# Prompt attention scores: split operands in one tile against whole fp32 operands in two row tiles

**Profile.** The page is one execution under the profiler, slowest core; times in us unless marked ns, Lnnn a source line. Parts: engine busy times, 40 slices in busy tenths (PEclk is TensorE's granted clock), DMA queues, the critical chain, the costliest instruction groups (busy, mean ns, idle before and its releaser), DMA issues. The chain is left out here.

```text
span 1933.9 us, 31434 instructions
## 1 busy us (share of the span) xinstructions
PE 1822.0 (94%) x12115; PEld 1537.8 (80%) x12115; DVE 1043.3 (54%) x2536; ACT 755.9 (39%) x1583; POOL 263.4 (14%) x344
## 2 busy tenths in 40 slices
PE   7999998989999899999868999999999999999998
PEld 6777777877777666666646889989989989989987
DVE  6577885236666666666654344444444444444345
ACT  6444442116776656655543232212213213213211
POOL 1000000003444444444420000000000000000000
PEclk9999998989999999999988999999999999999999
DMA  6333233315665322222335223123123113112202
GB/s 229 103 128 134 71 109 115 132 45 145 175 174 161 108 92 90 90 92 85 105 99 168 77 79 106 47 66 109 44 66 109 44 66 109 44 66 92 83 23 97
DMA packets 172124, 192.30 MB, mean 99 GB/s; under 512 B 55351, under 2 KB 138551, under 8 KB 169705
## 3 DMA queue, kind: packets, MB, share of 16 engines
q1 hardware_dynamic: 169634, 175.70, 29.1%
q0 software_dynamic: 2352, 14.73, 2.2%
HBM read 168.72 MB, written 59.81 MB: 118 GB/s over the span
## 5 line engine op out<-in xcount | busy, mean ns | idle before, releaser
L2356 PE MATMUL o_py<-f_h_hi,m_gu_hi 128*128 128x384 f32 (+1 forms) x1056 | 196.6, 328 | 0.5 <-DVE m_gu_lo L2540 0.5
L2356 PE MATMUL o_py<-f_h_hi,m_gu_lo 128*128 128x384 f32 (+1 forms) x1056 | 195.2, 327 | 0.0
L2356 PE MATMUL o_py<-f_h_lo,m_gu_hi 128*128 128x384 f32 (+1 forms) x1056 | 195.2, 327 | 0.0
L1929 DVE CUSTOM_DVE_ANT_0 l_e<-l_s,k_masks 128x1024 f32<-128x1024 f32 (+3 forms) x192 | 138.5, 721 | 101.9 <-PE l_s L1574 100.7
L2356 PEld LDWEIGHTS o_py<-f_h_hi,m_gu_hi 128*128 128x128 f32 x1056 | 176.6, 188 | 10.8 <-issue 8.1
L1874 ACT ACTIVATE l_e<-l_e,l_nmin 128x640 f32<-128x640 f32 (+11 forms) x224 | 168.9, 754 | 32.5 <-DVE l_nmin L1929 30.8
L2356 PEld LDWEIGHTS o_py<-f_h_lo,m_gu_hi 128*128 128x128 f32 x1056 | 176.8, 188 | 0.0
L2356 PEld LDWEIGHTS o_py<-f_h_hi,m_gu_lo 128*128 128x128 f32 x1056 | 176.8, 188 | 0.0
L2591 DVE SCALAR_TENSOR_TENSOR a_kv_nat<-m_ext,m_taps,a_kv_nat 128x384 f32<-128x384 f32 (+1 forms) x66 | 37.9, 574 | 170.1 <-ACT m_ext L2479 157.1
L2478 ACT ACTIVATE a_kv_nat<-o_py,m_taps 128x384 f32<-128x384 f32 (+1 forms) x33 | 21.6, 654 | 272.5 <-PE o_py L2356 272.5
L1614 PE MATMUL l_t<-k_ident,l_e 128*128 128x128 f32 x816 | 123.7, 277 | 0.2 <-DVE l_pT L1926 0.2
(11 more groups left out here) (311 smaller groups left out, 3653.3 us busy)
## 6 DMA issues: line engine op xcount, KB each, us to landing
m_raw_gu<-in_w_gate SPq DMA_DIRECT2D x22, 512.0 KB, 3.9
m_raw_gu<-in_w_up SPq DMA_DIRECT2D x22, 512.0 KB, 5.2
m_raw_d<-in_w_down SPq DMA_DIRECT2D x11, 1024.0 KB, 4.8
k_first<-in_w_in SPq DMA_DIRECT2D x4, 2048.0 KB, 9.4
a_kd_k<-in_state_dil SPq DMA_DIRECT2D x8, 1024.0 KB, 8.2
a_kd_v<-in_state_dil SPq DMA_DIRECT2D x8, 1024.0 KB, 8.1
a_kd_k<-in_cache_slc SPq DMA_DIRECT2D x128, 64.0 KB, 1.8
out_dil_prompt<-p_z SPq DMA_DIRECT2D x16, 256.0 KB
```

Of the source, the lines that this page charges most:

```text
L1929: return nc.vector.tensor_tensor_reduce(out=dst, in0=src, in1=m, scale=1.0, scalar=CLAMP, op0=ALU.add, op1=ALU.min, accum_out=low)
L2356: last = nc.tensor.matmul(bank[q % 2][:, 0:w], ws[k][:, m, c, :], hs[:, c, t0:t0 + w], start=(j == 0 and c == 0), stop=(j == 2 and c == KC ...
```

**Timings so far.**

| | before |
|---|---|
| time, median of 3 | 1935.98 us |
| profiled execution, its own time | 1935.82 us |
| span of the profile | 1933.9 us |
| TensorE matmul busy | 1822.0 us (94%) |
| TensorE weight load busy | 1537.8 us (80%) |
| VectorE busy | 1043.3 us (54%) |
| ScalarE busy | 755.9 us (39%) |
| GpSimd busy | 263.4 us (14%) |

**Task.**

```python
def _dil_branch_prompt(q, kv, w, d):
    ...
    s = jnp.einsum('bcnqhe,bcnkhe->bcnhqk', qc, kb) * SCALE
    ...
    p, lse = _masked_softmax(s, mask[:, None])
    o = jnp.einsum('bcnhqk,bcnkhe->bcnqhe', p.astype(vb.dtype), vb)
```

**Modification.** The queries and the keys are no longer split. A query chunk is transposed as two 128 x 128 blocks (two token tiles each) and a key chunk as four 128 x 64 blocks; the copies out of the ring write the result to both halves of the partitions. A prompt unit of two or more key blocks is computed as two fp32 matmuls over 64 partitions each, in two row tiles: the first half of its keys into the end of one bank, the rest into the start of the next. The compressed scores alternate between the two row tiles. There are four score banks and a ring of three transpose banks. The operands of the compressed values stay split.

```diff
     for p in range(HB):
         z = base(p)
-        q_at(p + 1, z + 1, (z + 3, z + 4))
+        q_at(p + 1, (z + 3, z + 4))
         if p + 1 < HB:
-            k_at(p + 1, z + 1, (z + 4, z + 5, z + 6, z + 7), z + 6)
+            k_at(p + 1, (z + 4, z + 6), z + 6)
...
+def first_half(u):
+    kind, p, j = UNITS[u]
+    if kind == "c":
+        return TILES // 2 * NS
+    if kind in "dlw":
+        a, z = key_blocks(kind, j)
+        return (z - a) // 2 * P
+    return 0
...
-    used, at, prior = [-1, -1, -1], {}, {}
+    used, at, prior = [-1] * S_BANKS, {}, {}
     for u in range(NU):
-        n = -(-width(u) // 512)
-        first = min(range(3 - n + 1), key=lambda x: (max(used[x:x + n]), x))
+        n = 2 if first_half(u) else -(-width(u) // 512)
+        first = min(range(S_BANKS - n + 1), key=lambda x: (max(used[x:x + n]), x))
...
-RING = 4
+RING = 3
+S_BANKS = 4
...
-            def split(kind, n):
-                if kind == "Q":
-                    need(pool, q_hi, n + 1)
-                    nc.gpsimd.tensor_tensor(q_split[:, :, E:2 * E], b.q_nat[:, n % 2], q_split[:, :, 0:E].bitcast(F32), ALU.subtract).then_inc(q_lo, 1)
-                elif kind == "K":
-                    need(pool, k_hi, n + 1)
-                    nc.gpsimd.tensor_tensor(k_split[:, :, E:2 * E], b.kv_nat[:, n % 2, :, 0, :], k_split[:, :, 0:E].bitcast(F32), ALU.subtract).then_inc(k_lo, 1)
...
                     a, z = key_blocks(kind, j)
-                    lhs = qT[p % 2][:, j * P:(j + 1) * P]
-                    for c in range(a * P, z * P, 512):
-                        w = min(512, z * P - c)
-                        dst = out[:, c - a * P:c - a * P + w]
-                        nc.tensor.matmul(dst, lhs, kB[slot_of(m)][:, c:c + w], start=True, stop=False)
-                        last = nc.tensor.matmul(dst, lhs, kA[slot_of(m)][:, c:c + w], start=False, stop=True)
-                    last.then_inc(s_filled, 1)
+                    tok, keys = slice(j * P, (j + 1) * P), kT[slot_of(m)]
+                    w0, w = first_half(u), (z - a) * P
+                    if w0:
+                        nc.tensor.matmul(out[:, 0:w0], qT[p % 2][0:E, tok], keys[0:E, a * P:a * P + w0], start=True, stop=True)
+                    hp = slice(E, 2 * E) if w0 else slice(0, E)
+                    nc.tensor.matmul(out[:, w0:w], qT[p % 2][hp, tok], keys[hp, a * P + w0:z * P], start=True, stop=True).then_inc(s_filled, 1)
...
-                    for k in range(TILES):
-                        lhs, dst = qT[p % 2][:, k * P:(k + 1) * P], out[:, k * NS:(k + 1) * NS]
-                        nc.tensor.matmul(dst, lhs, kc_AB[:, g, 1, :], start=True, stop=False)
-                        last = nc.tensor.matmul(dst, lhs, kc_AB[:, g, 0, :], start=False, stop=True)
+                    for n in range(TILES):
+                        k, hp = n % 2 * (TILES // 2) + n // 2, slice(n % 2 * E, (n % 2 + 1) * E)
+                        last = nc.tensor.matmul(out[:, k * NS:(k + 1) * NS], qT[p % 2][hp, k * P:(k + 1) * P], kc_T2[hp, g, :], start=True, stop=True)
...
                 if kind == "Q":
-                    need(pe, q_lo, p + 1)
+                    need(pe, b.q_in[p % 2], 16 * (p // 2 + 1))
                     dst = ring(*e)
+                    for k in range(2):
+                        tiles = b.q_nat[:, p % 2, 4 * e[2] + 2 * k:4 * e[2] + 2 * k + 2, :].rearrange("p a n -> p (a n)")
+                        last = nc.tensor.transpose(dst[:, k * P:(k + 1) * P], tiles, ident[:])
+                elif kind == "K":
+                    need(pe, b.kv_in[p % 2], 32 * (p // 2 + 1))
+                    dst = ring(*e)
                     for k in range(4):
-                        last = nc.tensor.transpose(dst[:, k * P:(k + 1) * P].bitcast(F32R), q_split[:, 4 * e[2] + k, :], ident_r[:])
-                elif kind == "K":
-                    need(pe, k_lo, p + 1)
-                    dst = ring(*e)
-                    x = e[2] // 2 * E
-                    for k in range(4):
-                        last = nc.tensor.transpose(dst[:, k * P:(k + 1) * P].bitcast(F32R), k_split[:, e[2] % 2 * 4 + k, x:x + 2 * E], ident_r[:])
+                        last = nc.tensor.transpose(dst[0:E, k * P:(k + 1) * P], b.kv_nat[:, p % 2, 4 * e[2] + k, 0, :], ident[:])
...
-                dst, src = qT[p % 2][:, e[2] * 512:(e[2] + 1) * 512], src[:]
+                dst = qT[p % 2][:, e[2] * 512:(e[2] + 1) * 512].rearrange("p (a x n) -> p a x n", x=2, n=P)
+                for x in range(2):
+                    for half in range(2):
+                        ins = copy(dst[half * E:(half + 1) * E, :, x, :], src[x * E:(x + 1) * E, 0:2 * P].rearrange("p (a n) -> p a n", n=P))
...
-                dst, src = (kA, kB)[e[2] // 2][slot_of(p)][:, e[2] % 2 * 512:(e[2] % 2 + 1) * 512], src[:]
+                for half in range(2):
+                    ins = copy(kT[slot_of(p)][half * E:(half + 1) * E, e[2] * 512:(e[2] + 1) * 512], src[0:E, :])
```

More of the change, by code:

```diff
@@ L1108, in work_plan, with q_at, k_at @@
     split = {s: [] for s in range(-1, STAGES)}
-    def q_at(p, s, chunks):
-        split[s].append(("Q", p))
+    def q_at(p, chunks):
         for n, x in enumerate(chunks):
             turn[x].append(("Q", p, n))
-    def k_at(m, s, chunks, s_v):
-        split[s].append(("K", m))
+    def k_at(m, chunks, s_v):
         split[s_v].append(("V", m))
@@ L1119, in k_at @@
             turn[x].append(("K", m, n))
-    q_at(0, -1, (-1, -1))
-    k_at(0, -1, (-1, -1, -1, -1), 0)
+    q_at(0, (-1, -1))
+    k_at(0, (-1, -1), 0)
     for p in range(HB):
         z = base(p)
-        q_at(p + 1, z + 1, (z + 3, z + 4))
+        q_at(p + 1, (z + 3, z + 4))
         if p + 1 < HB:
-            k_at(p + 1, z + 1, (z + 4, z + 5, z + 6, z + 7), z + 6)
+            k_at(p + 1, (z + 4, z + 6), z + 6)
         for n in range(KD):
@@ L1131, in work_plan @@
     z = base(HB - 1)
-    k_at(8, z - 1, (z, z + 1, z + 2, z + 3), z + 1)
-    k_at(9, z + 4, (z + 5, z + 6, z + 7, z + 8), z + 6)
+    k_at(8, (z, z + 2), z + 1)
+    k_at(9, (z + 5, z + 7), z + 6)
     split[z + 6].append(("C", 0))
@@ L1138, in work_plan @@
         if p + 1 < PASSES:
-            q_at(p + 1, z + 3, (z + 8, z + 12))
+            q_at(p + 1, (z + 8, z + 12))
         for n, x in enumerate((10, 11, 13)):
@@ L1144, in work_plan @@
         if p in (HB + 2, HB + 3):
-            k_at(p, z + 2, (z + 5, z + 6, z + 7, z + 9), z + 4)
+            k_at(p, (z + 5, z + 7), z + 4)
     split[base(HB + 2) + 12].append(("C", 1))
@@ L1280, in attend @@
         sem = lambda name: ctx.enter_context(nc.semaphore(name))
-        late = sb("l_late", [P, 2 * SEQ], F32R)
+        late = sb("l_late", [P, 2 * SEQ])
         late_v = sb("l_late_v", [P, 2, TILES, E])
[L1283 to L1286, removed]
         v_held = [sb(f"l_v{k}", [P, TILES, E])[:] for k in range(3)] + [late_v[:, 0]]
[L1288 to L1291, removed]
+        kT = [sb(f"l_kT{k}", [P, SEQ])[:] for k in range(3)] + [late[:, 0:SEQ]]
+        qT = [sb(f"l_qT{k}", [P, SEQ]) for k in range(2)]
+        kc_T2 = sb("l_kc_T2", [P, GA, NS])
         vc_split = sb("l_vc_split", [P, GA, 2 * E], F32R)
@@ L1316, in attend @@
         ks_T, kw_T = kdT_flat[:, 0:PAST], kdT_flat[:, PAST:PAST + WIN]
-        s_all = ctx.enter_context(nc.psum_tensor("l_s", [P, 3 * 512], F32))
+        s_all = ctx.enter_context(nc.psum_tensor("l_s", [P, S_BANKS * 512], F32))
         S_AT, S_PRIOR = score_banks()
-        s_ps = lambda u: s_all[:, S_AT[u] * 512:min(S_AT[u] * 512 + 1024, 3 * 512)]
+        s_from = lambda u: S_AT[u] * 512 + (512 - first_half(u) if first_half(u) else 0)
+        s_ps = lambda u: s_all[:, s_from(u):min(S_AT[u] * 512 + 1024, S_BANKS * 512)]
         t_ps = [ctx.enter_context(nc.psum_tensor(f"l_t{k}", [P, 512], F32)) for k in range(RING)]
@@ L1326, in attend @@
         taken = {"a": sem("l_taken_by_act"), "v": sem("l_taken_by_dve")}
-        ident_made, zeroed, tails = sem("l_ident_made"), sem("l_zeroed"), sem("l_tails")
-        q_hi, q_lo, k_hi, k_lo, v_kept, c_hi, c_lo = (sem("l_" + x) for x in ("q_hi", "q_lo", "k_hi", "k_lo", "v_kept", "c_hi", "c_lo"))
+        zeroed, tails = sem("l_zeroed"), sem("l_tails")
+        v_kept, c_hi, c_lo = (sem("l_" + x) for x in ("v_kept", "c_hi", "c_lo"))
         sel_ready, dve_c, pool_c = sem("l_sel_ready"), sem("l_dve_c"), sem("l_pool_c")
@@ L1360, in attend @@
         Q_CHUNKS = lambda p: [("Q", p, n) for n in range(2)]
-        K_CHUNKS = lambda m: [("K", m, n) for n in range(4)]
+        K_CHUNKS = lambda m: [("K", m, n) for n in range(2)]
         def last_job(m):
@@ L1371, in attend @@
         BEFORE = {m: max([x for x in range(m) if slot_of(x) == slot_of(m)], default=None) for m in range(12)}
-        order_q = [e[1] for s in range(-1, STAGES) for e in split_at[s] if e[0] == "Q"]
-        order_k = [e[1] for s in range(-1, STAGES) for e in split_at[s] if e[0] == "K"]
```

(62 more changed lines are left out.)

**After the run.** Slower: a run takes 0.68% more time than it did.

The kernel takes 1949.83 us after the change (1949.55 to 1950.48, 4 runs) against 1935.8 us before on the same chip: 1.0068 of the time before, with an interval of 1.0055 to 1.0080. It is 14 us slower, where 6 us faster was forecast. The profiled span is 1947.8 us against 1933.9, a difference of 13.9 us.

What follows compares the result with a forecast made beforehand. The prediction took TensorE as the limit, busy for 511 of 554 us of attention. Its terms, 20 - 17 - 4 - 3 - 14 + 12 = -6 us, gave 1930 us, range 1893 to 1968.

Steps and rivals of the forecast that it cites:

- the price of a score in two row tiles: Prompt scores on TensorE: tiled streaming level with before, plus an estimated 0.1 us for each of 192 units, +20 us.
- the sum: Whole kernel: 20 - 17 - 4 - 3 - 14 + 12 = -6 us, so 1930 us.
- TensorE as the limit: Attention, 440 to 994 us: TensorE busy 511 of 554 us, VectorE and ScalarE about 365 and 351.
- Level: 640-key unit's scores: longer half of 384 columns takes 0.70 us if row tiles overlap, against 0.74 before.
- The rate of 1.83 ns a column: Whole fp32 in column tiles: eight 256-column products take 1.87 us, 0.47 for each side-by-side pair; row tiles assumed likewise.
- Removed work: TensorE: 160 fewer query and key transposes, about -17 us; compressed scores halve their matmuls, -4 us by estimate.
- Waits: TensorE: four score banks mostly end 15.4 us of waiting, -14 us; three transpose banks and four copies add about twelve.
- the forecast's two terms: TensorE's waits with banks shared anew: -14 us at the score banks, +12 us at the transpose ring.
- Start of the attention: Splits on ScalarE and GpSimd vanish; these engines have slack, so only the attention's start gains, some -3 us.
- The strongest way to slower: Prompt scores: row tiles do not overlap, 816 key blocks stream singly at 0.23 us, adding about 90 us: 2020 us.

**Why the prediction was wrong.**

The measured time is 1949.8 us, 14 us more than before, where 6 us less was forecast; the direction was wrong, and the time lay within the range of 1893 to 1968 us.

The step that failed is the price of a score in two row tiles. The forecast called it level with the old score and added 0.1 us a unit for entering and leaving the tiles, 20 us in all. The scores alone took that up: they grew from 121.6 to 140.3 us, and 10.6 us of that went when the halves were made even (320 and 320 columns for 640 keys instead of 256 and 384). What the sum lacked is the transposes over the full array in front of the tiled scores and behind them: those of the probabilities, the same instructions as before, grew from 93.9 to 116.4 us. Of these 22.5 us, 5.7 came when the banks alone were shared anew in the old kernel (three for the ring, four for the scores), 11.4 went when the row tiles alone were undone in the changed one, and the other 5.4 came with the rest of the change.

The main cause is thus that TensorE changes its arrangement around every one of the 192 prompt units. It is shown by undoing the row tiles alone, with the same operands and banks: a 128-key unit, two records over 128 columns, fell from 0.41 to 0.22 us, the first transpose behind a score from 0.165 to 0.11 us, and the last one in front of a score from 0.20 to 0.11. Over the attention that is some 41 us by estimate, 0.21 a unit, against the same operands over the full array. With operands stored as float32r, so that each half is one pass instead of two, the 0.16 us behind a score stayed. With two units' scores one behind the other, one entry and exit less saved 0.20 us. Row tiles do beat whole fp32 matmuls one after the other, for without them the kernel was slower still, 1977.85 us. But the old split scores over the full array were as fast as evenly halved tiles (0.74 us for 640 keys in both), and over all units faster (121.6 us against 129.7), so against them nothing was earned that could pay for the transposes. The second cause is the uneven halves: with even ones the kernel took 1943.11 us, some 7.5 us less than the change as it stands, and still 5.6 us more than before.

The Trainium skill, page "TensorEngine Tiling (Array Packing)", section "Tiling Modes" under "Key Properties", says that a change of the tiling mode drains TensorE. The trace agrees: behind row tiles the weights of the next transpose were loaded only when it started (506.00), 0.42 us after the start of the last score record; over the full array before they were loaded 0.04 us ahead, under a running score record.

Point by point:

- TensorE as the limit: right. It stays busy for 517 of 554 us, and the attention lengthened by what TensorE was given.
- "Level", 0.70 against 0.74 us for 640 keys: wrong, 0.85. The rate of 1.83 ns a column came from sixteen records in a row inside one arrangement, where the entry is paid once for eight products; a unit of two products pays it whole. In the tiles 384 columns streamed in 0.64 us, and 0.21 us came on top. That the scores grew by just about the 20 us of the sum is luck: more than half of it is the uneven halves.
- Removed work, 21 us: right as a sum, 20.7, with luck in its parts. The query and key transposes gave 13 us instead of 17, the compressed scores 7 instead of 4.
- Waits, 14 us off for the banks and 12 us on for the ring: the kinds right, the ring's size not. The banks' 15.4 us went, and the ring's waits rose from about 4 to about 23 us. The new share of banks alone on the old kernel cost 3 us (1.0016 of the time before, 1.0004 to 1.0028), where the forecast's two terms made 2 us of gain.
- Start of the attention, 3 us earlier: 2.4 us. Not foreseen: the output projection behind the attention took 5.2 us less up to the channel mixer, 2.7 of them in its idle time; why is open.
- The strongest way to slower, row tiles that don't overlap: it did not come about. The tiles start 0.01 us apart.

**What to carry to other kernels.**

Price a tiled matmul by a short unit between full-array work, not by a long run inside tiles: here each visit to the tiles cost 0.2 us within the unit, 0.06 us at the transpose behind it and 0.09 at one in front, which a saving of half the streaming must first earn back. Look at the work around the changed instructions too, since unchanged transposes took 22 us more. Compare like with like: the distance from a transpose to the next start was 0.05 or 0.11 us depending on the type of what came next. And split in equal parts where two parts run side by side: the longer one is the time.

**What the runs showed of the hardware that was not expected.**

A TensorE that is given less to do can lose clock. Busy time by window in the run with one pass in the row tiles:

```profile
440.00:994.00 554.00, 490.09 (x4032) 312.94 (x4033) 380.56 (x1194) 354.18 (x855) 202.49 (x275) 0.96 0.41 119
```

The granted clock (third column from the end) is 0.96 of the full 2.4 GHz where it was 1.00 before and after the change, and the products with the values, which nothing had changed, took 135 us instead of 125. What such a loss looks like is seen in the run with two units' scores at a time, first by window, then in the timeline:

```profile
500.00:502.00 2.00, 0.32 (x4) 0.26 (x5) 1.96 (x4) 1.96 (x5) 0.00 (x0) 1.00 0.68 170
502.00:505.00 3.00, 3.00 (x16) 1.63 (x12) 0.66 (x3) 1.43 (x4) 0.96 (x1) 0.52 0.40 87
```

```profile
501.73 3.36 PE L1662 MATMUL l_o<-l_pT,l_v 128*64 128x256 f32 x16 [1.68 <-DVE l_acc L2077]
```

After 1.68 us without work the clock stood near its lower level of 1.2 GHz (0.52) for the next 3 us, and sixteen records with the values took 3.36 us, where the same sixteen took 1.95 us before: here the wait was paid twice. It is not always so. Another wait of 1.68 us in the same run, from 555.4 us, and one of 2.88 us in the changed kernel, from 651.7 us, passed at the full clock; what decides it was not settled.
